# A transformer encoder layer on eight cores: the first half of x normalised in two pieces of 256 tokens

## The diff under test

x's first half is loaded, squared and summed in two pieces of 256 tokens. The first piece is folded twice and summed in rows as before, at half the width. The load of the second piece stands in the queue behind the weights of k = 0 and ahead of ada's slice 1; it is folded once, summed by columns, and its reciprocal root is spread to a row through a diagonal matrix, a matmul and a copy. VectorE sums ada's slice 1 between these steps, and scales block 1 ahead of low_h of the second piece. Of the unused matmuls 17 are left, where 26 were.

```diff
-            for q in range(4):
-                x_load(0, q)
+            first_load(0)
             for k in range(NK):
+                if k == 1:
+                    first_load(1)
...
-            keep_busy(8)
-            take(7, x_std, 1)
-            pe.wait_ge(x_summed, 1)
-            add_rows(0, first=True)
-            keep_busy(2)
-            pe.wait_ge(x_folded, 3)
-            add_rows(4)
-            pe.wait_ge(x_folded, 4)
-            add_rows(6, last=True).then_inc(x_ssq, 1)
-
+            keep_busy(6)
+            sum_rows()
             keep_busy(6)
...
-            keep_busy(10)
-            for piece, projections in enumerate((early, late)):
+            keep_busy(5)
+
+            def first_products(piece, tiles):
+
                 pe.wait_ge(h_lo[0], piece + 1)
-                for kind, s, b in projections:
+                for kind, s, b in tiles:
                     take_for(kind, s, b)
                     pe.wait_ge(w_lo, 1 if kind == "K" else 2)
                     three_products(bank[b], s, wk if kind == "K" else wv, 0)
+
+            first_products(0, PROJ[0:2])
+            sum_columns()
+            first_products(0, PROJ[4:5])
+            spread_second()
+            first_products(0, PROJ[5:6])
+            first_products(1, PROJ[2:4])
+            first_products(1, PROJ[6:N_FIRST])
...
-            for q in range(4):
-                squares(0, q)
-            root(0)
+            first_squares(0)
+            root_rows()
             act.wait_ge(silu_mm, 1)
             act.activation(silu_rows[:, :], ps[0][:, :, :].rearrange("p a c -> p (a c)"), ACT.Copy).then_inc(silu_set, 1)
             split_w(0)
             high_h(0, 0, 0)
-            high_h(0, 0, 1)
+            first_squares(1)
+            root_columns(2, slice(2, 4), ps[3][:, :, SUM])
...
             scale_column(1)
+            act.wait_ge(x_spread, 1)
+            act.activation(r_x[:, 0, SECOND], bank[7][:, SECOND], ACT.Copy).then_inc(x_set, 1)
+            high_h(0, 0, 1)
...
+            def fold_pair(piece, j):
+
+                tokens = (FIRST, SECOND)[piece]
+                dve.wait_ge(x_squared, 2 * piece + j + 1)
+                return dve.tensor_tensor(x_sq[:, 4 * j:4 * j + 2, tokens], x_sq[:, 4 * j:4 * j + 2, tokens],
+                                         x_sq[:, 4 * j + 2:4 * j + 4, tokens], ALU.add)
...
+            def inverse_columns(n, blocks):
+
+                width = blocks.stop - blocks.start
+                dve.wait_ge(x_std, n)
+                dve.reciprocal(rstd_c[:, blocks], std_c[:, blocks]).then_inc(x_rstd, 1)
+                dve.wait_ge(x_rstd, n)
+                dve.tensor_tensor(root_diag[:, blocks, :], const("identity").unsqueeze(1).broadcast_to([P, width, P]),
+                                  rstd_c[:, blocks].unsqueeze(2).broadcast_to([P, width, P]), ALU.mult
+                                  ).then_inc(x_diag, 1)
...
-            inverse_root(0, 0)
+            inverse_rows()
             dve.wait_ge(silu_set, 1)
             sum_shift(0)
             scale_column(0)
...
             low_h(0, 0, 0)
-            inverse_root(0, 1)
+            fold_pair(1, 0).then_inc(x_folded, 1)
+            sum_scale(1)
+            fold_pair(1, 1).then_inc(x_folded, 1)
+            sum_shift(1)
+            inverse_columns(2, slice(2, 4))
             scaled(0, 0, 1)
-            sum_scale(1)
+            scaled(0, 1)
             low_h(0, 0, 1)
-            sum_shift(1)
             for k in range(1, NK):
-                scaled(0, k)
+                if k > 1:
+                    scaled(0, k)
                 if k + 1 < NK:
                     sum_scale(k + 1)
                 low_h(0, k)
```

More of the change, by code:

```diff
@@ L71 @@
 N_FIRST = 7
+SUM = 8
+FIRST, SECOND = slice(0, 256), slice(256, 512)
 DONE = {(kind, s): n + 1 for n, (kind, s, _) in enumerate(PROJ)}
@@ L213, in hymba_kernel @@
         wo_in = [sem(f"wo_in{i}") for i in range(2)]
-        angle_done, x_folded, gate_mult = sem("angle_done"), sem("x_folded"), sem("gate_mult")
+        angle_done, x_paired, gate_mult = sem("angle_done"), sem("x_paired"), sem("gate_mult")
+        x_folded = sem("x_folded")
         column_step = sem("column_step")
@@ L323, in params_load, with first_load, second_load @@
                 sp.dma_start(par[:, piece], params[:, piece]).then_inc(semaphore, 16)
-            def x_load(half, q):
-                sp.dma_start(xt[:, half, 2 * q:2 * q + 2, :], x_t[half, q]).then_inc(x_in[4 * half + q], 16)
+            def first_load(piece):
+                for j in range(2):
+                    n = 2 * piece + j
+                    sp.dma_start(xt[:, 0, 4 * j:4 * j + 4, piece_of(piece)[1]],
+                                 x_t[n].rearrange("p (k t) -> p k t", k=4)).then_inc(x_in[n], 16)
+            def second_load(q):
+                sp.dma_start(xt[:, 1, 2 * q:2 * q + 2, :],
+                             x_t[4 + q].rearrange("p (k t) -> p k t", k=2)).then_inc(x_in[4 + q], 16)
             sp.dma_start(pos_i, positions).then_inc(load, 16)
@@ L350, in _ @@
             for q in range(4):
-                x_load(1, q)
+                second_load(q)
             sp.wait_ge(shift_sum, 5)
@@ L416, in three_products, with sum_rows, sum_columns, spread_second @@
                 return pe.matmul(o, h_of(slot, 1, k), w[:, k, 0, 0:n], start=False, stop=(k == NK - 1))
-            def add_rows(b, first=False, last=False):
-                return pe.matmul(bank[7], ones[:, :], x_sq[:, b, :], start=first, stop=last)
+            def sum_rows():
+                take(7, x_std, 1)
+                for j in range(2):
+                    pe.wait_ge(x_folded, j + 1)
+                    sums = pe.matmul(bank[7][:, FIRST], ones[:, :], x_sq[:, 4 * j, FIRST], start=(j == 0), stop=(j == 1))
+                sums.then_inc(x_ssq, 1)
+            def sum_columns():
+                for b in (6, 7):
+                    take(b, x_std, 2)
+                for j in range(2):
+                    pe.wait_ge(x_folded, j + 3)
+                    for t in range(2):
+                        block = slice((2 + t) * P, (3 + t) * P)
+                        for k in (4 * j, 4 * j + 1):
+                            sums = pe.matmul(bank[6 + t][:, SUM:SUM + 1], x_sq[:, k, block], ones[:, 0:1],
+                                             start=(k == 0), stop=(k == 5))
+                sums.then_inc(x_ssq, 1)
+            def spread_second():
+                take(7, x_set, 1)
+                pe.wait_ge(x_diag, 1)
+                pe.matmul(bank[7][:, SECOND], ones[:, :], x_sq[:, 2, SECOND], start=True, stop=True).then_inc(x_spread, 1)
             for b in range(2):
@@ L454, in _ @@
             last.then_inc(mod_first, 1)
-            early = [p for p in PROJ[:N_FIRST] if p[1] < HT // 2]
-            late = [p for p in PROJ[:N_FIRST] if p[1] >= HT // 2]
-            keep_busy(10)
-            for piece, projections in enumerate((early, late)):
+            keep_busy(5)
+            def first_products(piece, tiles):
                 pe.wait_ge(h_lo[0], piece + 1)
-                for kind, s, b in projections:
+                for kind, s, b in tiles:
                     take_for(kind, s, b)
@@ L468, in _ @@
                     if k == NK - 1 and n == 5:
-                        take(7, x_std, 2)
-                        pe.wait_ge(x_summed, 4)
+                        take(7, x_std, 3)
+                        pe.wait_ge(x_summed, 3)
                         for t in range(HT):
@@ L521, in turn @@
                 last.then_inc(turned, 1)
-            take(7, x_set, 1)
-            pe.wait_ge(x_diag, 1)
+            take(7, x_set, 2)
+            pe.wait_ge(x_diag, 2)
             pe.matmul(bank[7], ones[:, :], x_sq[:, 2, :], start=True, stop=True).then_inc(x_spread, 1)
@@ L729, in _, with first_squares, second_squares, root_rows @@
             act.activation(silu_c, param("c"), ACT.Silu).then_inc(setup_act, 1)
[L731 to L736, removed]
+            def first_squares(piece):
+                tokens = piece_of(piece)[1]
+                for j in range(2):
+                    act.wait_ge(x_in[2 * piece + j], 16)
+                    act.activation(x_sq[:, 4 * j:4 * j + 4, tokens], xt[:, 0, 4 * j:4 * j + 4, tokens], ACT.Square
+                                   ).then_inc(x_squared, 1)
+            def second_squares(q):
+                act.wait_ge(x_in[4 + q], 16)
+                act.wait_ge(x_spread, 1)
+                act.activation(x_sq[:, 2 * q:2 * q + 2, :], xt[:, 1, 2 * q:2 * q + 2, :], ACT.Square
                                ).then_inc(x_squared, 1)
-            def root(half):
-                act.wait_ge(x_ssq, half + 1)
+            def root_rows():
+                act.wait_ge(x_ssq, 1)
                 act.wait_ge(setup_dve, 1)
-                act.activation(std_c if half else r_x[:, 0, :], bank[7][:, 0:HT] if half else bank[7], ACT.Sqrt,
-                               bias=eps, scale=1.0 / D).then_inc(x_std, 1)
```

(43 more changed lines are left out.)

## The computation

```python
def _layer(x, c, cos, sin, ...):
    mod = jax.nn.silu(c) @ w_ada + b_ada
    shift, scale, gate = jnp.split(mod, 3, axis=-1)
    h = _rmsnorm(x, norm_gain) * (1.0 + scale[:, None, :]) + shift[:, None, :]
    proj = h @ w_in
    qa, ka, va, ga, qb, kb, vb, gb = jnp.split(proj, IN_SPLITS, axis=-1)
    # per-head RMSNorm and rotary positions on q and k of both groups
    ya = _windowed_gqa_sink(qa, ka, va, sink_a)
    yb = _diff_attention(qb, kb, vb, lam, subln_gain, lambda_init)
    y = jnp.concatenate([ya * jax.nn.silu(ga), yb * jax.nn.silu(gb)], axis=-1) @ w_out
    return x + gate[:, None, :] * y

def _rmsnorm(x, gain):
    y = x * lax.rsqrt(jnp.mean(x * x, axis=-1, keepdims=True) + EPS)
    return y * gain
```

## Where the time went without the edit

| what | value |
|---|---|
| time, median of 3 runs | 228.29 us (226.86 to 231.37) |
| time of the profiled execution | 228.12 us, span 226.2 us on its slowest core (core 6) |
| spans of the eight cores | 222.3 to 226.2 us |
| granted clock, cores 0 to 7 | 1.0, 1.0, 1.0, 0.985, 1.0, 1.0, 0.975, 0.985 |
| busy, share of the span | PE 92%, VectorE 69%, ScalarE 43%, GpSimd 34% |
| 31 to 40 us: VectorE, PE busy | 8.66 us, 8.89 us of 9.00 us; DMA share 1.01, 342 GB/s |
| 68 to 74 us: granted clock of core 6 | 0.50 |

### Its profile

One profiled execution on the slowest core, in us unless ns is written; L12 is line 12 of the kernel. 1 busy time (PEld: TensorE's weight loads), 2 busy tenths in 40 slices (PEclk: granted clock), 3 DMA queues, 4 the chain that ended last, 5 costly groups with the idle time before them and its releaser, 6 DMA issues.

```text
span 226.2 us, 2751 instructions; the slowest of 8 cores (222.3 to 226.2 us)
## 1 busy us (share of the span) xinstructions
PE 208.3 (92%) x979; PEld 154.9 (68%) x979; DVE 155.1 (69%) x265; ACT 96.3 (43%) x179; POOL 77.7 (34%) x82
## 2 busy tenths in 40 slices
PE   0988859999889999999999999999998999999994
PEld 0948647776675799888888658645676667578763
DVE  2769999999898999996653213306777776568313
ACT  2365245845864553333321211207436536965100
POOL 0000000000000520999659857952208896400000
PEclk9999999999995599999999999999999999999998
DMA  2999999999900003000037319499991328800002
GB/s 56 292 325 334 325 332 340 324 327 306 314 20 0 0 3 93 0 0 3 0 119 254 94 56 272 190 244 293 339 363 57 93 71 189 347 0 0 0 3 93
DMA packets 8511, 36.59 MB, mean 162 GB/s; under 512 B 1201, under 2 KB 1841, under 8 KB 6706
## 3 DMA queue, kind: packets, MB, share of 16 engines
q1 hardware_dynamic: 8498, 36.42, 50.4%
HBM read 35.89 MB, written 0.52 MB: 161 GB/s over the span
## 4 chain that ended last, share of the span: by engine, by line
PE 63%; DVE 19%; ACT 7%; DMA 4%; issue 4%; SPq 1%; DVEq 0%; ACTq 0%
PE ps L414 8%; PE ps L416 8%; PE ps L415 8%; PE ps L586 7%; PE ps L662 6%; DMA xt<-in_x_t 4%; PE ps L495 3%; PE ps L576 3%; PE ps L615 3%; DVE wk L1100 2%; PE ps L520 2%; DVE wv L1100 2%; DVE h_a L1091 2%; PE ps L545 2%; DVE ada_raw L1065 2%
## 5 line engine op out<-in xcount | busy, mean ns | idle before, releaser
L1435 POOL TENSOR_TENSOR rot<-kn,tab_kb 128x256 f32<-128x256 f32 x8 | 7.0, 900 | 77.8 <-DVE kn L1172 77.8
L1450 POOL TENSOR_TENSOR gate_in<-gate_in,small 128x512 f32<-128x512 f32 x16 | 17.1, 1068 | 16.5 <-DMA gate_in<-in_w_gate 16.5
L1453 POOL TENSOR_TENSOR gate_row<-gate_row,gate_in 128x512 f32<-128x512 f32 x16 | 21.3, 1328 | 1.3
L414 PE MATMUL ps<-wk,h_a 128*128 128x512 f32 x32 | 13.3, 417 | 4.8 <-DVE wk L1100 2.9
L1158 DVE TENSOR_REDUCE stat<-sq 128x8 f32<-128x512 f32 (+1 forms) x7 | 4.7, 668 | 16.9 <-ACT sq L824 10.0
L1080 DVE SCALAR_TENSOR_TENSOR xt<-xt,small,r_x 128x512 f32<-128x512 f32 (+1 forms) x17 | 13.7, 813 | 1.6 <-ACT r_x L844 1.5
L414 PE MATMUL ps<-wv,h_a 128*128 128x512 f32 x32 | 14.1, 440 | 0.7 <-ACT r_x L844 0.7
L415 PE MATMUL ps<-wv,h_a 128*128 128x512 f32 x32 | 13.7, 427 | 0.0
L416 PE MATMUL ps<-wv,h_a 128*128 128x512 f32 x32 | 13.6, 426 | 0.0
L414 PE MATMUL ps<-wv,h_b 128*128 128x512 f32 x32 | 13.2, 413 | 0.0
L414 PE MATMUL ps<-wk,h_b 128*128 128x512 f32 x32 | 13.0, 408 | 0.0
(11 more groups left out here) (231 smaller groups left out, 573.6 us busy)
## 6 DMA issues: line engine op xcount, KB each, us to landing
xt<-in_x_t SPq DMA_DIRECT2D x8, 512.0 KB, 8.8
w_slot<-in_w_kv SPq DMA_DIRECT2D x8, 512.0 KB, 10.4
gate_in<-in_w_gate SPq DMA_DIRECT2D x16, 256.0 KB, 3.3
ada_raw<-in_ada SPq DMA_DIRECT2D x3, 1024.0 KB, 14.9
ada_more<-in_ada SPq DMA_DIRECT2D x2, 1024.0 KB, 14.7
ada_third<-in_ada SPq DMA_DIRECT2D x2, 1024.0 KB, 16.6
w_qb<-in_w_own SPq DMA_DIRECT2D x1, 2048.0 KB, 9.7
w_qa<-in_w_own SPq DMA_DIRECT2D x1, 2048.0 KB, 10.1
```

Source lines behind the costliest of these rows:

```text
L414: pe.matmul(o, h_of(slot, 0, k), w[:, k, 0, 0:n], start=(k == 0), stop=False)
L1450: pool.tensor_tensor(gate_in[:, n % 2, :], gate_in[:, n % 2, :], silu_c[:, n // 2:n // 2 + 1].broadcast_to([P, CW]), ALU.mult).then_inc(ga ...
L1453: pool.tensor_tensor(gate_row[:, half], gate_row[:, half], gate_in[:, n % 2, :], ALU.add).then_inc(gate_sum, 1)
```

## Measured

Slower: a run takes 0.87% more time than it did.

The changed kernel takes 229.95 us (median of 7 runs) beside 227.79 us for the kernel before (also 7 runs). The ratio is 1.0087, with a 95% interval of 1.0053 to 1.0121; it leaves out slow executions, in which some cores ran longer at a lower granted clock. That is 2.0 us more. Spans of the eight cores went from 222.3 to 226.2 us before to 224.3 to 227.5 us after.

What follows compares the result with a forecast made beforehand. VectorE was taken to set the pace from about 22 to 62 us. Its terms put the sums of ada's third slice at 33.0 us, 1.7 us later than before, carried to the end: 229.8 us, range 226.0 to 233.3 us.

Steps and rivals of the forecast that it cites:

- the sum: VectorE's arrival at ada's third slice's sums: 23.0 + 6.65 + 0.69 + 0.48 + 1.8 + 0.4 = 33.0 us.
- landing of slice 1: Load of ada's second slice: lands near 23.0 us, with the same bytes ahead of it after the change.
- TensorE's lower clock: TensorE gets thin from 17 to 30 us and its clock may fall; no time was added for it.
- VectorE sets the pace to 62 us: Depth loop from about 22 to 62 us: the chain of waits runs through VectorE, one round about every 5.1 us.
- its rounds have slack to recover: TensorE's rounds, after it gets thin from 17 to 30 us: they can recover a fall of its clock.
- An earlier first product is worth nothing in itself: TensorE's first product starts about 3 us earlier, but what counts is when VectorE reaches ada's third slice's sums.
- The wait for slice 1: VectorE, ready at about 20 us, waits to 23.0 us for ada's second slice, the last fold behind it.
- The way from slice 1 to the sums of slice 2: VectorE's first round: 6.65 us before, plus fold 0.69, scaling 0.48, root-to-copy steps about 1.8, ScalarE wait 0.4 us.
- The later rounds can't make it up: Depth loop after its first round: the 1.7 us of lateness is carried to the end.

Runs made afterwards that it cites:

- both repairs: Changed kernel with the last fold ahead of VectorE's sums of ada's slice 1, plus added unused matmuls; second run 0.9989 times the kernel before, first without interval.

## Afterwards

### Why the prediction was right in the sum, and where steps missed

The time was predicted at 229.8 us and measured at 229.95 us. That it came so close is in part luck: the sum's landing of slice 1 was too late, its way behind the landing too short, and it put TensorE's lower clock at nothing.

**The cause of the loss.** The change puts a wait and a round trip through TensorE into VectorE's first round of the depth loop, and TensorE goes through that round trip, and the products right behind it, for the most part at half clock. VectorE waits 1.35 to 2.79 us for slice 1 of ada, with the last fold of x's second piece behind it; behind the fold come column sums, a tile's products, the spread and the copy. TensorE, on core 2 busy for 3.65 of the 6.00 us from 17 to 23 us (5.27 before), runs exactly this at a granted clock of 0.50, that is 1.2 GHz: the column sums took 1.87 us, where they took 1.05 us at 1.00. On the mean of the eight cores VectorE starts the rest of h (low_h) for the second piece at 29.55 us instead of 25.70 us, and the second sum of ada's slice 2 (the one for the shift, the last step of the first round) at 33.26 us instead of 31.21 us. TensorE starts the column sums for x's second half at 69.22 us instead of 66.55 us, and the kernel is 0.87% or 2.0 us slower. With the fold moved ahead of the slice the kernel took 1.0036 times the time of before (0.9994 to 1.0077); with unused matmuls added so that the clock stayed at 1.00, 1.0001 times (0.9962 to 1.0041). On one chip, side by side, the changed kernel took 1.0080 times (1.0034 to 1.0125) and the one with both repairs 0.9989 times (0.9945 to 1.0033): the two repairs together take the loss away.

**VectorE sets the pace to 62 us: true before, not after the change.** The prediction took this from the kernel before, and wrote that TensorE's clock may fall but that "its rounds have slack to recover". In the kernel before the chain of waits runs through VectorE and ScalarE from 35 to 65 us (on core 5 a load of x is part of it). The changed kernel was profiled twice, and in both profiles the chain runs through TensorE's products alone there, on all eight cores. From 41 to 66 us TensorE is busy for 24.93 to 25.00 of 25.00 us at a granted clock of 0.81 to 0.85, where before it was busy for 23.42 to 24.40 us at 1.00; so there was no slack. Core 6 shows it apart from VectorE: VectorE is not late at the sums of slice 2 there (31.18 us beside 31.36 us), and TensorE's column sums for the second half still start 1.5 us late (68.06 us beside 66.59 us). With the fold moved, the clock fell to 0.50 as well, but it was 1.00 from 41 to 66 us, and these column sums started at 66.79 us on the mean: at full clock the slack was there.

**An earlier first product is worth nothing in itself: held.** TensorE's first product starts at 19.34 us on the mean of the cores instead of 22.44 us, 3.1 us earlier, close to the 3 us predicted. VectorE is then ready for slice 1 at 20.0 us and waits to 22.09 us; what is left of the lead goes in the way behind. Even with both repairs the kernel is no faster than before.

**The wait for slice 1: held in kind, its size was off.** The prediction had the slice land near 23.0 us and VectorE ready at about 20 us, a wait of 3 us. The wait is there on all cores, 2.1 us on their mean, and ends at 22.09 us (21.16 to 23.47 us): 0.9 us earlier than the sum had it. The 23.0 us were read on core 6 alone. On the mean of the eight cores the slice landed at 22.4 us in the kernel before, so that the same bytes ahead did give nearly the same landing.

**The way from slice 1 to the sums of slice 2: too short in the sum.** The sum had 10.0 us for it (33.0 - 23.0); measured were 11.17 us. With TensorE's clock kept at 1.00 the same program order took 10.16 us; so about 1.0 us of the 1.2 us goes with the half clock. The sum also has no term for the three products that stand between column sums and spread in TensorE's program: on core 2 they took 1.50 us, and 0.80 us at full clock. The prediction looked at the rounds of the projection, and not at these short steps for which VectorE waits.

The Trainium skill, page "TensorE: Matmul & The Clock Gate", section "Part 1: The HAM clock gate", gives the array two states, 1.2 and 2.4 GHz, and says that activity of the engine is what lifts the lower one. The traces agree: the granted clock was 0.50 on core 2 from 23 to 31 us without the added unused matmuls and 1.00 with them.

**A low clock is not a loss by itself.** With only 17 of the 26 unused matmuls in the kernel before, the clock fell to 0.50 in the same stretch (23 to 26 us on core 7), and the time was 0.9950 times that of before (0.9901 to 0.9999). There VectorE hardly paused (busy for 2.90 of 3.00 us from 23 to 26 us), and from 41 to 66 us the clock was 1.00 on all cores. The change is what put TensorE's short steps on VectorE's path.

**The later rounds can't make it up: held.** From the second sum of slice 2 to that of slice 7 VectorE takes 25.97 us after (59.23 - 33.26) and 26.03 us before (57.24 - 31.21), on the means of the cores. TensorE loses more: its column sums for the second half start 10.0 us behind the latter sum (69.22 - 59.23), before 9.3 us (66.55 - 57.24).

**What stays open.** The shares of wait and clock can't be told apart as two terms, since either repair shortens the same way: in the traces the fold moved ahead gives back 1.75 of VectorE's 2.05 us, the kept clock 1.29, both in the second run 1.64. These do not follow the order of the times, whose intervals are about 0.4% to either side; that of the fold moved ahead overlaps with that of the unrepaired change. What the stretch at 0.81 adds is not shown. The single repairs ran on a chip where the clock was 1.00 from 41 to 66 us, and the changed kernel was not run there; part of what they gain may be this. With both repairs on the chip that granted about 0.81 there, TensorE's column sums started 9.8 us behind VectorE's last sum of ada (67.54 - 57.72), 0.5 us more than before; TensorE's products made up the chain there on most cores, and the kernel was not slower; whether the kernel before had the low clock there on that chip is not in a trace. The late part of the run moves the time as well: the slowest core of the kernel before (226.2 us) is the one whose clock was 0.50 from 68 to 74 us, the other seven took 222.3 to 224.7 us, so that the mean of the eight spans rose by 2.4 us with the change and the longest span by 1.3 us. Why the kernel before gains a little with fewer unused matmuls is not known.

### What to carry to other kernels

When a load's position in the queue moves, ask what the engine that sets the pace will stand waiting for next: put nothing behind that wait in its program that starts a round trip through other engines. If a change puts short matmuls on the path of another engine, look at what TensorE does just ahead of them; here the same matmuls took 1.8 to 1.9 times as long at half clock (column sums 1.87 us beside 1.05 us, a product 0.43 us beside 0.23 us), and taking nine unused matmuls out of the kernel before, and nothing else, lowered the clock. Then ask again which engine sets the pace: here it was VectorE before the change and TensorE after it. And when a sum agrees with the measured time, still compare its terms: here a landing put 0.9 us too late hid a way put 1.2 us too short, and a slack that was not there.

### What the runs showed of the hardware

- The granted clock has a third value here. In the changed kernel's first profile all eight cores run at about 0.81 in some stretch between 41 and 68 us. The kernel with both repairs had 1.00 there on one chip and 0.81 to 0.86 on another, where it took 0.9989 times the time of before (0.9945 to 1.0033). The kernel before had 1.00 on all eight cores from 41 to 66 us with TensorE busy for 23.42 to 24.40 of 25.00 us. The Trainium skill, page "TensorE: Matmul & The Clock Gate", section "Part 1: The HAM clock gate", tells of a current limit that takes a whole die to 13/16 of the clock; the value agrees (13/16 = 0.8125). That it holds for a whole die does not show here: in the changed kernel's first profile one stretch lasted 26.5 us on cores 4 and 5 and 27.3 us on cores 6 and 7, which are one die.
- The load of slice 1 took 2.74 to 3.98 us to issue on the eight cores of the changed kernel, where it took 0.48 to 0.78 us before. Right ahead of it now stands x's second piece, whose rows are 256 tokens or 1 KB; that this is the reason was not tested. On the page the packets under 2 KB went from 1841 to 3889 and all packets from 8511 to 10047, that is 2048 small ones in place of 512 larger ones. The slice landed no later for it: at 22.1 us on the mean of the cores, before at 22.4 us.
